# Two decoder trunk layers on eight cores: the order of the first loads and of the mixer's steps

**Trace summary.** One profiled execution on the slowest core, in us unless ns is written; L12 is line 12 of the kernel. 1 busy time (PEld: TensorE's weight loads), 2 busy tenths in 40 slices (PEclk: granted clock), 3 DMA queues, 4 the chain that ended last, 5 costly groups with the idle time before them and its releaser, 6 DMA issues.

```text
span 1523.3 us, 25686 instructions; the slowest of 8 cores (1507.5 to 1523.3 us)
## 1 busy us (share of the span) xinstructions
PE 1463.1 (96%) x8668; PEld 828.4 (54%) x8668; DVE 766.9 (50%) x1342; ACT 587.0 (39%) x1136; POOL 534.8 (35%) x719
## 2 busy tenths in 40 slices
PE   5889999999998999999999999999999899999996
PEld 2544444445475666666565444444456566666653
DVE  6874544423766457522386454342286744433376
ACT  4266543003256654211236645300233675421135
POOL 1715341235322444133422534123342153313415
PEclk9989999999999999999999999999999999999998
DMA  9575954554936545444664755544564555645823
GB/s 197 92 147 78 187 76 64 75 84 63 146 62 99 85 70 78 63 83 67 99 112 73 148 76 77 76 69 70 90 114 76 93 84 77 91 84 104 151 52 113
DMA packets 115710, 142.76 MB, mean 94 GB/s; under 512 B 50592, under 2 KB 57792, under 8 KB 115520
## 3 DMA queue, kind: packets, MB, share of 16 engines
q0 software_dynamic: 58256, 106.08, 46.7%
q1 hardware_dynamic: 57328, 35.04, 8.7%
HBM read 232.13 MB, written 16.95 MB: 164 GB/s over the span
## 4 chain that ended last, share of the span: by engine, by line
PE 83%; DVE 6%; DMA 4%; issue 3%; ACT 3%; POOL 1%; SPq 0%; DVEq 0%; ACTq 0%; POOLq 0%
PE pb L575 48%; PE pb L749 29%; PE pb L588 3%; PE pb L654 2%; DMA yd<-R 1%; DMA H<-xt 1%; DVE N L982 1%; DMA R<-yd 1%; DMA WS<-w_pp 1%; ACT R L866 1%; PE pb L667 1%; DVE pb L1317 1%; DVE H L982 1%; DVE R L982 1%; DVE RS L1193 0%
## 5 line engine op out<-in xcount | busy, mean ns | idle before, releaser
L575 PE MATMUL pb<-N,WS 128*128 128x384 bf16 (+2 forms) x3584 | 624.9, 336 | 4.2 <-DVE N L982 1.8
L575 PEld LDWEIGHTS pb<-N,WS 128*128 128x128 bf16 x3584 | 350.3, 98 | 271.7 <-issue 12.6
L749 PE MATMUL pb<-R,WS 128*128 128x512 bf16 (+2 forms) x2464 | 433.7, 339 | 0.0
L749 PEld LDWEIGHTS pb<-R,WS 128*128 128x128 bf16 x2464 | 240.9, 98 | 191.9 <-issue 1.0
L1301 DVE TENSOR_SCALAR pb<-pb 128x512 f32<-128x512 f32 (+2 forms) x320 | 187.6, 595 | 235.7 <-PE pb L575 214.6
L842 ACT ACTIVATE SQ<-H 128x512 bf16<-128x512 f32 (+2 forms) x250 | 134.5, 541 | 356.1 <-DVE H L1311 327.3
L958 ACT ACTIVATE R<-pb 128x512 bf16<-128x512 f32 (+2 forms) x320 | 163.0, 514 | 236.3 <-DVE pb L1301 235.9
L1416 POOL TENSOR_TENSOR R<-R,SQ 128x384 f32<-128x384 f32 (+4 forms) x130 | 131.4, 1018 | 174.4 <-ACT SQ L842 170.0
L1310 DVE TENSOR_TENSOR pb<-pb,RS 128x512 f32<-128x512 f32 (+2 forms) x80 | 47.7, 596 | 287.8 <-PE pb L749 287.8
L575 PE MATMUL pb<-R,WS 128*128 128x512 bf16 (+2 forms) x896 | 174.4, 349 | 1.3 <-DMA WS<-w_pp 0.9
L575 PEld LDWEIGHTS pb<-R,WS 128*128 128x128 bf16 x896 | 89.2, 100 | 76.1 <-issue 10.6
(11 more groups left out here) (179 smaller groups left out, 1196.7 us busy)
## 6 DMA issues: line engine op xcount, KB each, us to landing
WS<-w_up POOLq DMA_DIRECT2D x128, 256.0 KB, 4.2
WS<-w_down POOLq DMA_DIRECT2D x124, 256.0 KB, 4.5
WS<-w_in POOLq DMA_DIRECT2D x59, 256.0 KB, 5.0
WS<-w_out POOLq DMA_DIRECT2D x32, 256.0 KB, 5.1
WS<-w_pg POOLq DMA_DIRECT2D x24, 256.0 KB, 7.7
H<-xt SPq DMA_DIRECT2D x16, 256.0 KB, 11.9
yt<-H SPq DMA_DIRECT2D x16, 256.0 KB, 5.3
gd<-R SPq DMA_DIRECT2D x12, 256.0 KB, 3.8
```

Of the source, the lines that this page charges most:

```text
L575: ins = nc.tensor.matmul(pb[:, 0:cols], self.WS[self.wslot[i]][:, k0 + k, :], rhs(k), start=(at == 0), stop=(at == len(order) - 1))
L749: ins = nc.tensor.matmul(pb[:, 0:t.w], self.WS[self.wslot[i]][:, k, :], self.HID[:, kq * 8 + k, t.lo:t.lo + t.w], start=(kq == 0 and k == ...
```

**Timings so far.**

| | before |
|---|---|
| time, median of 3 runs | 1522.39 us |
| the profiled execution's own time | 1524.38 us |
| its span on the slowest core | 1523.3 us |
| spans of the 8 cores | 1507.5 to 1523.3 us |
| TensorE busy | 1463.1 us (96%) |
| VectorE busy | 766.9 us (50%) |
| ScalarE busy | 587.0 us (39%) |
| GpSimd busy | 534.8 us (35%) |
| TensorE busy in the first 20 us | 2.94 us |
| TensorE busy from 60 to 80 us | 16.82 us |

**Reference program.**

```python
n = rms_norm(h, g_mix)
a_v, a_g, u_b, c_b, c_c, c_x = jnp.split(n @ w_in, ...)      # 1024 -> 2 * 384 + 256 + 3 * 384
glu = a_v * jax.nn.sigmoid(a_g)
ya = causal_depthwise_conv(ge, conv_a_w) + conv_a_b            # width 31; ge = history, then glu
out_a = jax.nn.silu(layer_norm(ya, ln_a_g, ln_a_b))
pooled = multiscale_pool(ue, pos0)                             # trailing means over 2, 4, 8, 16
out_b = jnp.einsum("btgc,gcd->btgd", pooled, pool_w) * pool_scale
out_c = c_b * causal_depthwise_conv(ve, conv_c_w)              # width 3; ve = history, then c_c * c_x
h = h + jnp.concatenate([out_a, out_b, out_c], axis=-1) @ w_out
m = rms_norm(h, g_mlp)
h = h + jnp.square(jax.nn.relu(m @ w_up)) @ w_down             # 1024 -> 4096 -> 1024
gate = jax.nn.sigmoid(rms_norm(h, g_ple) @ w_ple_gate)
h = h + gate * (p_i @ w_ple_proj)
```

**Patch.** The sync engine issues the mask and the first taps ahead of x, and the second taps after chunk 2 of the first tile instead of after chunk 7. GpSimd issues the last five w_in loads of pass 0 ahead of the window sums win1, after waiting for a normed chunk 4 of tile b, instead of after the group sum yadd2; win1 itself stands at another place of the list. Some fifty steps in the lists of the passes are exchanged.

```diff
-        held, begun = first[12:], False
+        held, begun, primed = first[12:], False, False
         for at, (what, kind, n, m, t) in enumerate(STEPS):
             if what == "win":
+                if (n, m) == (0, 1):
+                    primed = True
+                    pool.wait_ge("n", "nx", -1, 4, SEG_TILES[0][1].idx)
+                    for i in [i for i in held if self.worder[i][0] == "w_in"]:
+                        load(i)
+                        held.remove(i)
                 windows(n, m)
...
                 add_groups(n, m)
-                if (n, m) == (0, 2):
-                    for i in [i for i in held if self.worder[i][0] == "w_in"]:
-                        load(i)
-                        held.remove(i)
...
-                if begun:
+                if begun or primed and self.worder[i][0] == "w_in":
                     load(i)
...
-        load_x(SEG_TILES[0][0], range(2))
         nc.sync.dma_start(out=self.MSK[:], in_=self.msk).then_inc(*M.dma("msk_in"))
         load_taps(0)
-        load_x(SEG_TILES[0][0], range(2, 8))
+        load_x(SEG_TILES[0][0], range(3))
         load_taps(1)
+        load_x(SEG_TILES[0][0], range(3, 8))
         load_x(SEG_TILES[0][1])
```

The list of pass 0, its start and its end (those of the other passes are changed in the same manner):

```diff
-    win1 yadd0 raw0a ss'0a raw1a sq'0a sq'1a sq'2a sq'3a diag0 rx0a raw2a raw3a raw4a sq'4a rx1a sq'5a sq'6a rx2a rx3a
-    rx4a rx5a rx6a sq'7a sq'0b rx7a diag1 rx0b rx1b root'7a sq'1b sq'2b ss'1a raw5a ss'2a raw6a ss'3a ss'4a ss'5a raw7a
...
-    c0b conv2 lnsum0 conv3 ysq0 us0b ysq1 ysq2 yadd2 yq3 ysq3 ysq4 yadd3 tap.phases0 wm1 yadd4 yq4 yq5 var0 conv4 conv5
-    c1a lnsum1 lnsum2 ysq5 cc1a cent0 lnsum3 lnsum4 lnsum5 stat0 tap.newest0 gx1a nrm0 c1b c2a cc1b silu0 c2b pool0a cb0a
-    pool0b cb0b cb1a cent1 tap.older0 wm0 gx1b keep0 gated0 nrm1 gx2a tap.oldest0 tap.phases1 cent2 tap.newest1 cc2a cbm0a
-    nrm2 tap.older1 gated1 tap.oldest1 cbm0b gx2b cbm1a tap.phases2 gated2 tap.older2 tap.oldest2 cb1b cb2a pool1a pool1b
-    cb2b mixb0a silu1 cc2b silu2 mixb0b tap.newest2 mixb1a mixb1b cbm1b cbm2a cbm2b yadd5 win0
+    raw0a sq'0a sq'1a sq'2a sq'3a sq'4a sq'5a sq'6a diag0 diag1 rx0a rx1a rx2a rx3a rx4a rx5a rx6a sq'7a rx7a rx0b rx1b
+    sq'0b sq'1b raw1a ss'0a sq'2b raw2a raw3a root'7a raw4a ss'1a ss'2a ss'3a raw5a ss'4a ss'5a ss'6a ss'7a ss'0b ss'1b
...
+    diag2 glu1a glu2a glu1b diag3 a2b glu2b gx0a diag4 sg2b cc0a cc0b diag5 yq0 gx0b yq1 yq2 win1 yadd0 yadd1 c0a conv0
+    conv1 c0b u0b conv2 ysq0 ysq1 ysq2 ysq3 us0b cc1a ysq4 ysq5 yadd2 keep0 yq3 yadd3 wm1 yadd4 yq4 tap.phases0 yq5 gx1a
+    var0 lnsum0 conv3 conv4 conv5 lnsum1 lnsum2 cent0 lnsum3 c1a lnsum4 lnsum5 stat0 nrm0 c1b c2a c2b cc1b tap.newest0
+    silu0 pool0a pool0b cb0a cb0b pool1a pool1b wm0 cent1 tap.older0 gx1b gated0 nrm1 tap.phases1 cent2 tap.oldest0 nrm2
+    tap.older1 gx2a gx2b gated1 cbm0a cbm0b tap.oldest1 tap.phases2 cbm1a tap.older2 gated2 cb1a cb1b cb2a cb2b
+    tap.newest1 cc2a cc2b silu1 silu2 tap.oldest2 cbm1b cbm2a cbm2b yadd5 win0 tap.newest2 mixb0a mixb0b mixb1a mixb1b
```

More of the change, by code:

```diff
@@ L142 @@
     0: """
-    win1 yadd0 raw0a ss'0a raw1a sq'0a sq'1a sq'2a sq'3a diag0 rx0a raw2a raw3a raw4a sq'4a rx1a sq'5a sq'6a rx2a rx3a
-    rx4a rx5a rx6a sq'7a sq'0b rx7a diag1 rx0b rx1b root'7a sq'1b sq'2b ss'1a raw5a ss'2a raw6a ss'3a ss'4a ss'5a raw7a
-    ss'6a ss'7a raw0b rx2b rx3b rx4b raw1b raw2b ss'0b ss'1b ss'2b ss'3b sq'3b xn'0a rx5b rawout0a sq'4b sq'5b raw3b raw4b
-    raw5b ss'4b rx6b rx7b xn'1a xn'2a xn'3a rawglu0a xn'4a xn'5a rawsg0a sq'6b sq'7b ss'5b root'7b raw6b raw7b ss'6b ss'7b
@@ L147 @@
-    xn'6a xn'7a rawout0b rawsg0b xn'0b xn'1b rawglu0b xn'2b a1a sg1a sg2a xn'3b xn'4b xn'5b xn'6b xn'7b a2a u0a a1b diag2
-    glu1a glu2a glu1b diag3 a2b us0a sg1b sg2b glu2b diag4 cc0a cc0b yq0 yq1 gx0a yadd1 diag5 yq2 gx0b c0a conv0 conv1 u0b
-    c0b conv2 lnsum0 conv3 ysq0 us0b ysq1 ysq2 yadd2 yq3 ysq3 ysq4 yadd3 tap.phases0 wm1 yadd4 yq4 yq5 var0 conv4 conv5
-    c1a lnsum1 lnsum2 ysq5 cc1a cent0 lnsum3 lnsum4 lnsum5 stat0 tap.newest0 gx1a nrm0 c1b c2a cc1b silu0 c2b pool0a cb0a
-    pool0b cb0b cb1a cent1 tap.older0 wm0 gx1b keep0 gated0 nrm1 gx2a tap.oldest0 tap.phases1 cent2 tap.newest1 cc2a cbm0a
@@ L152 @@
-    nrm2 tap.older1 gated1 tap.oldest1 cbm0b gx2b cbm1a tap.phases2 gated2 tap.older2 tap.oldest2 cb1b cb2a pool1a pool1b
-    cb2b mixb0a silu1 cc2b silu2 mixb0b tap.newest2 mixb1a mixb1b cbm1b cbm2a cbm2b yadd5 win0
+    raw0a sq'0a sq'1a sq'2a sq'3a sq'4a sq'5a sq'6a diag0 diag1 rx0a rx1a rx2a rx3a rx4a rx5a rx6a sq'7a rx7a rx0b rx1b
+    sq'0b sq'1b raw1a ss'0a sq'2b raw2a raw3a root'7a raw4a ss'1a ss'2a ss'3a raw5a ss'4a ss'5a ss'6a ss'7a ss'0b ss'1b
+    raw6a ss'2b raw7a rx2b rx3b rx4b raw0b ss'3b raw1b raw2b ss'4b raw3b raw4b sq'3b sq'4b rx5b rawout0a xn'0a xn'1a rx6b
@@ new lines @@
+    xn'2a rx7b xn'3a xn'4a rawglu0a xn'5a rawsg0a sq'5b sq'6b sq'7b raw5b ss'5b ss'6b ss'7b root'7b raw6b raw7b xn'6a
+    xn'7a xn'0b rawsg0b sg1a xn'1b xn'2b rawout0b a1a us0a sg2a sg1b xn'3b xn'4b xn'5b rawglu0b xn'6b xn'7b a2a u0a a1b
+    diag2 glu1a glu2a glu1b diag3 a2b glu2b gx0a diag4 sg2b cc0a cc0b diag5 yq0 gx0b yq1 yq2 win1 yadd0 yadd1 c0a conv0
+    conv1 c0b u0b conv2 ysq0 ysq1 ysq2 ysq3 us0b cc1a ysq4 ysq5 yadd2 keep0 yq3 yadd3 wm1 yadd4 yq4 tap.phases0 yq5 gx1a
+    var0 lnsum0 conv3 conv4 conv5 lnsum1 lnsum2 cent0 lnsum3 c1a lnsum4 lnsum5 stat0 nrm0 c1b c2a c2b cc1b tap.newest0
@@ L154 @@
+    silu0 pool0a pool0b cb0a cb0b pool1a pool1b wm0 cent1 tap.older0 gx1b gated0 nrm1 tap.phases1 cent2 tap.oldest0 nrm2
+    tap.older1 gx2a gx2b gated1 cbm0a cbm0b tap.oldest1 tap.phases2 cbm1a tap.older2 gated2 cb1a cb1b cb2a cb2b
+    tap.newest1 cc2a cc2b silu1 silu2 tap.oldest2 cbm1b cbm2a cbm2b yadd5 win0 tap.newest2 mixb0a mixb0b mixb1a mixb1b
     """,
     1: """
-    u1a us1a u1b us1b u1c us1c win1 a0a sg0a root'7b ss'7b a0b glu0a sg0b past0 glu0b nple'0a nple'1a nple'2a nple'3a
-    nple'4a a0c sg0c glu0c glu1a nple'5a glu1b glu1c a1a sg1a nple'6a nple'7a a1b u0a a1c sg1b nple'0b nple'1b nple'2b
@@ L158 @@
[L158 to L166, removed]
+    yadd0 glu0a nple'0a glu0b u1a us1a u1b us1b u1c us1c win1 a0a ss'7b a0b a0c root'7b sg0a sg0b nple'1a nple'2a nple'3a
@@ new lines @@
+    glu0c past0 nple'4a sg0c nple'5a nple'6a nple'7a a1a a1b sg1a sg1b nple'0b nple'1b nple'2b glu1a sg1c us0a nple'3b
+    glu1b glu1c glu2a nple'4b a1c u0a a2a a2b glu2b nple'5b nple'6b nple'7b wm1 sg2a sg2b u0b u0c win0 a2c glu2c sg2c us0b
+    us0c state0 ple'0a ple'0b ple'1a ple'1b ple'2a ple'2b ple'3a ple'3b ple'4a ple'4b ple'5a ple'5b wm0 conv0 yq0 ple'6a
+    yadd1 ple'6b ple'7a ysq0 yq1 yq2 conv1 conv2 yadd2 conv3 conv4 conv5 yq3 yq4 yadd3 ysq1 ple'7b yq5 ysq2 ysq3 ysq4 cc0a
+    yadd4 c0a lnsum0 lnsum1 ysq5 yadd5 lnsum2 lnsum3 lnsum4 lnsum5 lnsum_s0 c0b c0c var0 gx0a cent0 nrm0 cent_s0 cent1
@@ new lines @@
+    gx0b stat0 stat_s0 cc0b cc0c c1a gx0c cent2 nrm1 tap.phases0 gx1a gx1b gated0 gx1c tap.older0 tap.phases1 c1b silu0
+    cc1a cc1b cc1c tap.newest0 tap.newest1 c1c cb0a cb0b cb0c nrm2 tap.older1 tap.oldest0 cbm0a gx2a gated1 cbm0b c2a c2b
+    silu1 cc2a cc2b cc2c silu2 gx2b tap.oldest1 gx2c cbm0c cbm1a gated2 c2c cb1a pool0a cb1b pool_s0 tap.phases2 cbm1b
+    silu_s0 mixb0a tap.newest2 mixb0b mixb0c cb1c pool0b pool0c pool1a mixb1a mixb1b cb2a cb2b mixb1c gated_s0 tap.older2
+    cbm1c tap.oldest2 cbm2a cbm2b cbm2c cb2c pool1b pool1c
@@ L167 @@
     """,
     2: """
[L169 to L177, removed]
@@ L178 @@
-    mixb0a c2b mixb0b cb2a pool0b pool1a mixb1a mixb1b tap.oldest2 cbm2a cbm2b pool1b cb2b
+    u1a u1b root'7c glu0a yadd0 win1 ss'7c us1a us1b sg0a a0a a0b sg0b past0 glu0b nple'0a glu1a nple'1a a1a sg1a nple'2a
+    nple'3a a1b sg1b nple'4a nple'5a nple'6a a2a sg2a a2b sg2b nple'7a nple'0b glu1b nple'1b nple'2b nple'3b nple'4b glu2a
+    glu2b u0a u0b nple'5b win0 nple'6b nple'7b nple'0c nple'1c nple'2c nple'3c nple'4c nple'5c nple'6c nple'7c ple'0a wm1
+    us0a ple'0b ple'0c us0b ple'1a ple'1b ple'1c wm0 ple'2a ple'2b ple'2c ple'3a ple'3b ple'3c ple'4a ple'4b ple'4c ple'5a
@@ new lines @@
+    ple'5b ple'5c ple'6a ple'6b yq0 ple'6c ple'7a conv0 yq1 ple'7b yadd1 conv1 ple'7c conv2 conv3 yq2 conv4 yadd2 yq3 yq4
+    ysq0 ysq1 ysq2 ysq3 ysq4 ysq5 cc0a yadd3 conv5 c0a lnsum0 yadd4 lnsum1 lnsum2 keep0 yq5 yadd5 lnsum3 lnsum4 stat0 cc0b
+    var0 lnsum5 c0b cent0 cent1 gx0a gx0b nrm0 c1a c1b cc1a silu0 cc1b tap.newest0 gx1a tap.phases0 nrm1 cent2 gated0
+    tap.older0 tap.oldest0 gx1b silu1 cb0a cbm0a nrm2 cbm0b gated1 tap.newest1 cc2a tap.phases1 tap.older1 gx2a cb0b silu2
+    tap.oldest1 cc2b gx2b cb1a gated2 cbm1a tap.phases2 tap.newest2 cbm1b tap.older2 mixb0a c2a c2b mixb0b cb1b pool0a
@@ L179 @@
+    cb2a pool0b pool1a mixb1a mixb1b tap.oldest2 cbm2a cbm2b pool1b cb2b
     """,
```

**Estimate beforehand.** TensorE was taken to bound the kernel, busy for 1463.1 of 1523.3 us. From 1522.4 us, gains of 2.0 (start), 2.2 (five issues) and 2 us (lists) gave about 1516 us, range 1506 to 1526 us.

**Effect.** New time over old: 0.9958, so close to no change.

| | before | after |
|---|---|---|
| median of 21 runs each | 1520.13 us | 1513.93 us |
| ratio after / before | | 0.9958, 95% interval 0.9945 to 0.9971 |
| the profiled execution's span, slowest core | 1523.3 us | 1519.5 us |
| spans of the 8 cores in it | 1507.5 to 1523.3 us | 1504.5 to 1519.5 us |
| TensorE busy, slowest core | 1463.1 us | 1456.8 us |

The change saves 6.2 us.

The account below looks back on a forecast made before the run.

Parts of the forecast that it names:

- The lists: Exchanged steps of all four passes, acting on waits of 1 to 5 us in total each: 2 us gained.
- The start: Before the first product on raw x: mask and taps ahead let diagonals run while x arrives; 2.0 us gained.
- The five issues: Pass 0, GpSimd: weight issues moved ahead of the window sums fill idle time; 2.2 us of a 3.2 us wait gained.
- The other side: Pass 0 pool products stall some 5 us on PSUM banks, other passes 1 to 2 us each: 1531 us.

**Why the prediction was right, and where it was not.**

The sign, the size and the range held: 6.4 us less than the three runs known then were forecast (2.0 us from the start, 2.2 us from five moved weight issues, 2 us from the exchanged steps), and 6.2 us were measured. The sum came out by luck: one term was too small by nearly 5 us, another had the wrong sign by about as much, and the two cancelled.

The main cause of the gain is the exchanged steps in the lists of passes 1 to 3. With these alone the kernel took 1513.0 us, and a core (the median span of the cores at a mean granted clock of at least 0.988) took 1507.3 us against 1514.1 us before, 6.8 us less. With everything in pass 0 alone a core took 2.3 us less, and the first down product of the MLP came at 247.3 us as before.

**The lists, counted as 2 us.** This term of the sum was the most mis-sized: it measured 6.8 us for passes 1 to 3 alone. The idle time of TensorE in the mixer of pass 2 fell from 4.1 to about 2 us and its stage from 249.2 to 246.5 us, in every profile with the new list. The prediction had only the total of the waits before it, which named releasers of 1 to 5 us over the span and looked small, and the lists were taken to differ in some fifty steps; at least 79 of 209 steps changed place in the list of pass 0, 74 of 198 in that of passes 1 and 3, and 43 of 176 in that of pass 2. Another part is waits that come in some executions only, as that for the weights w_pp, up to 2.2 us, which 6 of 16 profiled cores had with the old lists and none of 48 with the new. Because the kernel's time is that of the slowest of eight cores, a wait that hits one core in three is in the time nearly always. No run separates the exchanged steps from each other, and about 2 us of the 6.8 us are not traced to a wait.

**The start, counted as 2.0 us.** The argument was that mask and taps ahead of x let the diagonals be built while x arrives. The first product came 2.3 us earlier (15.0 against 17.3 us), although x chunk 0, in place at 5.3 us before, came only at 12.7 us, since the taps now go ahead of it. With x ahead again in the new kernel the first product came at 19.9 us and a core took 3 to 4 us more; as the new list has two diagonals ahead of the first copy of x, part of that is a need which the list itself made. In the whole change nothing of the start was left at the convolution, whose first product came at 57.9 against 55.5 us, but that is the doing of the next term: with the five issues back in their old place it came at 53.3 us, and the first down product at 244.3 against 247.3 us. So this term, together with the new list of pass 0, was right in size.

**The five issues, counted as 2.2 us of a 3.2 us wait.** The wait of TensorE for GpSimd's last group sum fell to 1.0 us, by 2.2 us as forecast, and still the step failed twice. First, the issues did not hold that sum. It waited 1.11 us for VectorE in the kernel before, after the issues were done; with all five issues back in their old place and all else new TensorE waited 2.6 us, with three of them there 2.7 us, and the sum itself waited 1.1 and 2.3 us for VectorE. The fall to 1.0 us came with a convolution that started late and ran slowly: on core 4 TensorE reached the products on the sum 4.5 us later than with the issues back, and the sum ended 2.9 us later. Counted from the first convolution product the sum ended 0.7 us sooner (18.9 against 19.6 us), and that is all of the 2.2 us that the moved issues can have given. Second, the argument was that the issues fill idle time of GpSimd. That time was free on GpSimd and not on the DMA engines: the loads start with the store of the gated rows (the GLU output) that the first convolution depends on. The reload of these rows could be issued 12.4 instead of 4.0 us after the store, and TensorE waited 3.0 to 5.7 us for it, for which it had not waited before. With the issues back in their old place and all else new, a core took 1503.2 us against 1506.0 to 1507.4 us; with two issues early instead of five it took 1503.5 against 1506.0 us on the same chip. So this piece of the change costs about 3 us where 2.2 us of gain were counted.

That both sides meet on the same engines agrees with the Trainium skill, DMA: Bandwidth & Descriptors, section Issuing engines are not separate DMA queues: DMAs "will ultimately run on the same 16 DMA engines and interleave with each other, regardless of the engine that started them". Here the store was issued by the sync engine and the loads by GpSimd, and each load put about 1.7 us on the store; by that page the prediction could have asked what was in flight at 41 us.

**The other side, 1531 us by pool products that wait for PSUM banks which late copies of ScalarE free.** Only a shadow of it came: the wait in front of the pool products of pass 0 grew from between 2.5 and 3.2 us to 4.7 us, on every core. What ended it was a step of VectorE (the product c_c * c_x, L1161), and not a copy of ScalarE.

**What to carry to other kernels.**

Before a load is moved into an engine's idle time, look at the DMA share of that stretch and at which transfer there is on the path: the issue may be free and the transfer not. Let as many loads go early as end before the consumer is ready; here two cost nothing that was measured and five cost 2.5 us. Before work is taken away in front of a step that another engine waits for, look at what that step itself waits for: here it was VectorE, and GpSimd stood idle. In a kernel whose time is that of the slowest of several cores, judge a small change by the medians of the cores as well, and read an order change stage by stage on cores at full granted clock, as a gain in one pass and a loss in another add up to a sum that explains neither.

**What the runs showed of the hardware.**

- A store of 256 KB that met five loads of 256 KB, issued within 1.3 us of it by another engine, took 12.4 us instead of 4.0 us until the reload that depends on it could be issued; with two loads 7.6 us.
- The granted clock of TensorE fell to 0.5 (from 2.4 to 1.2 GHz) where TensorE had just stood still. With the whole change core 4 had it from 57.0 us for 3.4 us, right behind its wait of 3.6 us for the reload, and its first 40 convolution products took 4.0 us, against 2.4 us with the issues back in their old place; such a wait is paid more than once.
- In the profiled execution of the kernel before, cores 0 to 3 had several stretches of 5 to 9 us at a granted clock of 0.81, and cores 4 to 7 none. Their first down products stood 3 us apart (250.4 and 247.3 us), half of what the whole change is worth.
